# A hybrid decoder layer on 8 cores: where the sample keys are kept, how many value buffers there are, and two steps of the attention pipeline moved

### What is the reference?

```python
z = rms_norm(x, g_mix) @ w_in                  # 2048 -> b_gate|c_gate|h|q|k|v|gate_c|gate_a
u = c_gate * h_conv
conv_out = w[0]*u[t-2] + w[1]*u[t-1] + w[2]*u[t]
y_conv = (b_gate * conv_out) @ w_conv_out
# prompt attention: blocks of 128 queries, the block's keys and the block before
# sample attention: 8 new rows a sample, on its 128 cached keys and values and its own 8
s = q @ k.T * HEAD_DIM**-0.5 + bias
m = max(max(s), sink)
p = exp(s - m); p = p / (sum(p) + exp(sink - m))
attn = p @ v
h = x + (sigmoid(gate_c)*y_conv + sigmoid(gate_a)*(attn @ w_attn_out)) @ w_o
y = rms_norm(h + (silu(hn @ w_gate) * (hn @ w_up)) @ w_down, g_final)   # hn = rms_norm(h, g_ffn)
```

### What was edited?

All 16 samples' cached keys have places of their own, in the last 2 KB of weight slots 0 to 3, and are loaded between convolution loads 1 and 2. The first four of ten value buffers lie in the ends of slots 4 and 5, the rest where the key and value buffers were. The merge loads, which need whole slots, wait for the last sample step. A sample's weights are turned three steps after its keys, and its output comes four steps after. On ScalarE the copy of turned prompt weights stands ahead of the exponentials of the even slot (it was in the odd slot, behind them), and TensorE's output matmuls and ScalarE's copy of them come one pair earlier.

```diff
         ptq = at(13120, [256], BF16)
 
 
-        NKB, NVB = 3, 4
-        ckb = [at(KB(96) + i * 512, [256], BF16) for i in range(NKB)]
-        vsb = [at(KB(98) + i * 1024, [2, 2, 128], BF16) for i in range(NVB)]
+
+        NVB = 10
+        ckb = [at(W0 + q // 4 * 8192 + 6144 + q % 4 * 512, [256], BF16) for q in range(NSEQ)]
+        vsb = [at(W0 + (4 + i // 2) * 8192 + 6144 + i % 2 * 1024, [2, 2, 128], BF16) for i in range(4)]
+        vsb += [at(KB(96) + i * 1024, [2, 2, 128], BF16) for i in range(6)]
         kts = [at(KB(102) + i * 512, [2, 128], BF16) for i in range(2)]
         sbq = at(KB(103), [136], F32)
 
@@ -252,7 +254,7 @@
         v_cst = sem("v_cst")
         st_cst, st_kvo, st_win = sem("st_cst"), sem("st_kvo"), sem("st_win")
         p_l, v_t, v_m, a_e, v_r, v_n, p_t, a_p, p_o, a_o = (sem("at_" + n) for n in ("l", "t", "m", "e", "r", "n", "pt", "p", "po", "o"))
-        ld_k, ld_v = [sem(f"ld_k{i}") for i in range(NKB)], [sem(f"ld_v{i}") for i in range(NVB)]
+        ld_k, ld_v = sem("ld_k"), [sem(f"ld_v{i}") for i in range(NVB)]
         sp_b, sv_k, sv_t, sv_m, sv_p, sv_o, sa_e, sv_r, sv_n = (sem("sm_" + n) for n in ("b", "k", "t", "m", "p", "o", "e", "r", "n"))
         a_mg, v_mg = sem("a_mg"), sem("v_mg")
         h_in, v_wo = [sem(f"h_in{i}") for i in range(9)], sem("v_wo")
@@ -394,15 +396,12 @@
                     load(W_CONV + 2 * c + kh, w_in, kh * 1024, 8, CV0 + c * 384, 384)
 
             def cache_keys(q):
-                if q >= NKB:
-
-                    e.wait_ge(sp_b, q - NKB + 1)
-                e.dma_start(out=ckb[q % NKB], in_=ck[q]).then_inc(ld_k[q % NKB], 16)
+                e.dma_start(out=ckb[q], in_=ck[q]).then_inc(ld_k, 16)
 
             def cache_values(q):
                 if q >= NVB:
 
-                    e.wait_ge(sp_b, q - NVB + 4)
+                    e.wait_ge(sp_b, q - NVB + 5)
                 for u in range(2):
                     e.dma_start(out=vsb[q % NVB][:, :, u, u * 64:(u + 1) * 64],
                                 in_=cv[q].rearrange("p (i u d) -> p i u d", i=2, u=2)[:, :, u, :]).then_inc(ld_v[q % NVB], 16)
@@ -421,30 +420,34 @@
             for i in range(2):
                 e.memset(pbs[i].rearrange("p u k -> p (u k)"), 0.0).then_inc(g_z, 1)
                 e.memset(pq[i], 0.0).then_inc(g_z, 1)
-            for c in range(5):
-                conv_load(c)
+
+            conv_load(0)
+            conv_load(1)
+            for q in range(NSEQ):
+                cache_keys(q)
+            conv_load(2)
+            for i in range(4):
+                e.memset(vsb[i].rearrange("p i u c -> p (i u c)"), 0.0).then_inc(g_z, 1)
+            e.wait_ge(g_z, 12)
+            for q in range(4):
+                cache_values(q)
+            conv_load(3)
+            conv_load(4)
 
             e.wait_ge(v_t, 32)
-            for i in range(NVB):
+            for i in range(4, NVB):
                 e.memset(vsb[i].rearrange("p i u c -> p (i u c)"), 0.0).then_inc(g_z, 1)
             e.wait_ge(g_z, 8 + NVB)
-            for q in range(3):
-                cache_keys(q)
-            for q in range(4):
+            for q in range(4, NVB):
                 cache_values(q)
-            for q in range(3, 7):
-                cache_keys(q)
-                cache_values(q + 1)
             conv_load(5)
-            for q in range(7, 13):
-                cache_keys(q)
-                cache_values(q + 1)
+            for q in range(NVB, 15):
+                cache_values(q)
             conv_load(6)
-            for q in range(13, 16):
-                cache_keys(q)
-                if q + 1 < 16:
-                    cache_values(q + 1)
+            cache_values(15)
             conv_load(7)
+
+            e.wait_ge(sp_b, NSEQ + 4)
             for pair in range(8):
                 n = W_MRG + 3 * pair
                 load(n, w_in, 0, KC, GC0 + pair * 256, 256)
@@ -659,15 +662,16 @@
                     e.wait_ge(v_z, 2)
                     e.wait_ge(a_q, 32)
                     e.wait_ge(g_z, 8 + NVB)
-                q = v - 3
+                    e.wait_ge(ld_k, 16 * NSEQ)
+                q = v - 4
                 if 0 <= q:
                     e.wait_ge(sv_p, q + 1)
                 if 0 <= v - 1 < NSEQ:
                     e.wait_ge(sv_k, v)
                 if 0 <= v - 2 < NSEQ:
                     e.wait_ge(sv_t, v - 1)
-                if v >= 4:
-                    e.wait_ge(sv_o, v - 3)
+                if v >= 5:
+                    e.wait_ge(sv_o, v - 4)
                 if 0 <= q:
                     e.wait_ge(ld_v[q % NVB], 32 * (q // NVB + 1))
                     for i in range(2):
@@ -675,7 +679,7 @@
                             o = bank(7)[:, 392 + i * 32:424 + i * 32]
                             e.matmul(o, lhsT=vsb[q % NVB][:, i, u, :], rhs=q_cv(ptq[:, 0:128])[:, 4 * i:4 * i + 4, u, :], start=(u == 0), stop=False)
                             ins = e.matmul(o, lhsT=vz[:, 9, i, u, :], rhs=q_cv(ptq[:, 128:256])[:, 4 * i:4 * i + 4, u, :], start=False, stop=(u == 1))
-                q = v - 2
+                q = v - 3
                 if 0 <= q < NSEQ:
                     e.wait_ge(sv_n, 2 * q + 2)
                     e.transpose(out=bank16(7)[:, 256:384], in_=pq[q % 2], identity=ident_b)
@@ -690,9 +694,8 @@
                                            start=(i + u == 0), stop=(i + u == 2))
                 q = v
                 if q < NSEQ:
-                    e.wait_ge(ld_k[q % NKB], 16 * (q // NKB + 1))
                     for i in range(2):
-                        ins = e.transpose(out=bank16(7)[:, i * 128:(i + 1) * 128], in_=ckb[q % NKB][:, i * 128:(i + 1) * 128], identity=ident_b)
+                        ins = e.transpose(out=bank16(7)[:, i * 128:(i + 1) * 128], in_=ckb[q][:, i * 128:(i + 1) * 128], identity=ident_b)
                 ins.then_inc(sp_b, 1)
 
             for i in range(5):
@@ -705,9 +708,9 @@
                     if 0 <= s - 2 < NP:
                         turn(s - 2)
                 else:
-                    if s % 2 == 0 and 0 <= (s - 4) // 2 < NP // 2:
-                        output((s - 4) // 2)
-                    if 0 <= s - S0 < NSEQ + 3:
+                    if s % 2 == 1 and 0 <= (s - 3) // 2 < NP // 2:
+                        output((s - 3) // 2)
+                    if 0 <= s - S0 < NSEQ + 4:
                         sample(s - S0)
                 if t < NQS:
                     queries(1 + t // 5, t % 5)
@@ -941,19 +944,19 @@
                 if t >= NQS:
                     conv((t - NQS) // 13, (t - NQS) % 13)
                 if t % 2 == 0:
+                    if s % 2 == 1 and 0 <= (s - 3) // 2 < NP // 2:
+                        turned((s - 3) // 2)
                     if s < NP:
                         weights(s)
                 else:
-                    if s % 2 == 1 and 0 <= (s - 3) // 2 < NP // 2:
-                        turned((s - 3) // 2)
-                    if s % 4 == 2 and 0 <= (s - 6) // 4 < NP // 4:
-                        output((s - 6) // 4)
+                    if s % 4 == 1 and 0 <= (s - 5) // 4 < NP // 4:
+                        output((s - 5) // 4)
                     if 0 <= s - S0 - 1 < NSEQ:
                         sample(s - S0 - 1)
 
 
 
-            e.wait_ge(sp_b, NSEQ + 3)
+            e.wait_ge(sp_b, NSEQ + 4)
             for it in range(48):
                 n = G3[it % 3][1]
                 for j in range(2):
@@ -1191,12 +1194,14 @@
             def sample(v):
                 e.wait_ge(sp_b, v + 1)
                 if 0 <= v - 1 < NSEQ:
+                    if v >= 2:
+                        e.wait_ge(sv_n, 2 * v - 2)
                     e.tensor_tensor(out=sbq, in0=bank(7)[:, 256:392], in1=bias_s, op=ALU.add).then_inc(sv_t, 1)
                 if v < NSEQ:
                     e.tensor_copy(out=kts[v % 2].rearrange("p i k -> p (i k)"), in_=bank16(7)[:, 0:256]).then_inc(sv_k, 1)
-                if 0 <= v - 2 < NSEQ:
+                if 0 <= v - 3 < NSEQ:
                     e.tensor_copy(out=ptq, in_=bank16(7)[:, 256:512]).then_inc(sv_p, 1)
-                q = v - 3
+                q = v - 4
                 if 0 <= q:
                     e.tensor_copy(out=attnT[:, :, TP + q * 8:TP + q * 8 + 8],
                                   in_=bank(7)[:, 392:456].rearrange("p (m t) -> p m t", m=8)).then_inc(sv_o, 1)
@@ -1225,7 +1230,7 @@
                         scaled(s - 1)
                     if 0 <= s - S0 - 2 < NSEQ:
                         sample_scaled(s - S0 - 2)
-                elif 0 <= s - S0 < NSEQ + 3:
+                elif 0 <= s - S0 < NSEQ + 4:
                     sample(s - S0)
                 if t >= NQS:
                     conv((t - NQS) // 13, (t - NQS) % 13)
```

### What does the profiler show before the change?

How to read it: one execution, slowest core, us unless ns; L and a number is a source line. 1 busy time by engine, 2 the same in 40 slices (tenths; PEclk the granted TensorE clock), 3 DMA queues, 4 the chain that set the end, 5 groups by cost and what they waited for, 6 DMA issues and landing times.

```text
span 2088.0 us, 31583 instructions; the slowest of 8 cores (2077.4 to 2088.0 us)
## 1 busy us (share of the span) xinstructions
PE 1947.5 (93%) x12520; PEld 1021.6 (49%) x12520; DVE 734.1 (35%) x1416; ACT 363.0 (17%) x815; POOL 175.9 (8%) x192
## 2 busy tenths in 40 slices
PE   2599996799999999989799999999999999999998
PEld 2465554455555555534445454545454454545453
DVE  3424565564122222211511415151432415052427
ACT  2315443342111111100411000000000000000023
POOL 3100022201000000100000000000010000000000
PEclk9999998899999999999799999999999999999999
DMA  9727243456366555496633736354563745354424
GB/s 215 135 37 125 37 51 44 49 65 77 51 74 74 61 61 61 65 264 80 76 48 56 101 51 81 51 81 47 75 79 52 92 59 83 41 82 51 71 61 162
DMA packets 210312, 163.20 MB, mean 78 GB/s; under 512 B 15540, under 2 KB 194422, under 8 KB 206264
## 3 DMA queue, kind: packets, MB, share of 16 engines
q0 software_dynamic: 200448, 123.74, 47.1%
q1 hardware_dynamic: 9720, 37.43, 5.6%
HBM read 274.79 MB, written 14.03 MB: 138 GB/s over the span
## 4 chain that ended last, share of the span: by engine, by line
PE 86%; DMA 5%; DVE 4%; issue 3%; ACT 2%; SPq 0%; POOL 0%; DVEq 0%; ACTq 0%; POOLq 0%
PE psum L480 76%; PE psum L567 7%; DMA arena<-w_o 2%; DMA arena<-ck 1%; DMA arena<-x_ext 1%; DVE arena L1055 1%; DVE arena L1272 1%; ACT arena L918 1%; DMA arena<-hsel 1%; ACT arena L911 1%; PE psum L640 1%; PE psum L513 1%; PE psum L651 1%; PE psum L623 0%; DVE arena L1187 0%
## 5 line engine op out<-in xcount | busy, mean ns | idle before, releaser
L480 PE MATMUL psum<-arena 128*128 128x512 bf16 (+3 forms) x9744 | 1611.8, 328 | 8.2 <-DMA arena<-w_o 5.8
L480 PEld LDWEIGHTS psum<-arena 128*128 128x128 bf16 x9744 | 825.5, 98 | 792.7 <-issue 18.0
L1301 DVE TENSOR_TENSOR arena<-arena,psum 128x512 bf16<-128x512 f32 x132 | 73.2, 554 | 612.4 <-PE psum L480 612.4
L1307 DVE TENSOR_TENSOR arena<-arena,psum 128x512 f32<-128x512 f32 x360 | 246.5, 687 | 75.0 <-PE psum L480 74.3
L567 PE MATMUL psum<-arena 128*128 128x512 bf16 x1024 | 240.1, 383 | 0.0
L994 ACT ACTIVATE arena<-psum 128x512 f32<-128x512 f32 x132 | 64.8, 491 | 896.1 <-PE psum L480 896.1
L567 PEld LDWEIGHTS psum<-arena 128*128 128x128 bf16 x1024 | 96.8, 99 | 99.9 <-issue 3.3
L1246 DVE TENSOR_TENSOR arena<-arena,psum 128x512 f32<-128x512 f32 (+1 forms) x48 | 26.6, 554 | 251.6 <-PE psum L480 251.6
L963 ACT ACTIVATE arena<-psum 128x512 f32<-128x512 f32 (+1 forms) x96 | 47.2, 491 | 322.0 <-PE psum L480 321.3
L389 POOL DMA_DIRECT2D arena<-w_g x22 | 25.2, 1147 | 690.6 <-PE psum L480 690.6
L389 POOL DMA_DIRECT2D arena<-w_in x38 | 39.5, 1046 | 493.6 <-PE psum L480 373.3
(11 more groups left out here) (133 smaller groups left out, 749.1 us busy)
## 6 DMA issues: line engine op xcount, KB each, us to landing
arena<-w_in POOLq DMA_DIRECT2D x22, 1024.0 KB, 20.2
arena<-w_g POOLq DMA_DIRECT2D x22, 1024.0 KB, 13.3
arena<-w_u POOLq DMA_DIRECT2D x22, 1024.0 KB, 17.7
arena<-w_d POOLq DMA_DIRECT2D x22, 1024.0 KB, 8.8
arena<-x_ext SPq DMA_DIRECT2D x19, 1024.0 KB, 10.5
arena<-w_in POOLq DMA_DIRECT2D x16, 768.0 KB, 12.0
arena<-w_o POOLq DMA_DIRECT2D x8, 1024.0 KB, 31.9
y<-arena SPq DMA_DIRECT2D x8, 1024.0 KB, 4.0
```

The lines of the kernel that those rows point to most:

```text
L480: ins = e.matmul(out, lhsT=l, rhs=r, start=(k == 0), stop=(k == last))
L1301: e.tensor_tensor(out=guT[j % 2][:, mi, r0:r0 + n], in0=sgl[it % NSG][:, 0:n], in1=bank(gate_bank[it] + 1)[:, 0:n], op=ALU.mult).then_inc( ...
L1307: e.tensor_tensor(out=hs, in0=hs, in1=bank(down_bank[g]), op=ALU.add).then_inc(v_dn, 1)
```

### How fast was the old version?

| | before |
|---|---|
| time, median of 3 runs | 2091.23 us (2091.14 to 2091.29) |
| profiled execution: its time, span of the slowest core | 2089.55 us, 2088.0 us |
| spans of the 8 cores | 2077.4 to 2088.0 us |
| mean granted TensorE clock by core | 0.982 to 0.985 |
| TensorE matmul busy | 1947.5 us (93%) |
| VectorE busy | 734.1 us (35%) |
| ScalarE busy | 363.0 us (17%) |
| GpSimd busy | 175.9 us (8%) |

### What did the forecast say?

TensorE was taken to bound the stage from about 150 to 510 us; 22.5 + 5 + 5 + 4 = 36.5 us, less 3.5 for hidden waits, gave 33 us of gain: 2058 us, range 2050 to 2067.

### Faster or slower?

New time over old: 0.983, so faster.

| | before (same chip) | after |
|---|---|---|
| time, median | 2091.26 us | 2056.37 us |
| ratio, 95% interval | | 0.983, 0.9811 to 0.9849 |
| spans of the 8 cores | 2077.4 to 2088.0 us | 2046.4 to 2054.3 us |
| mean granted TensorE clock by core | 0.982 to 0.985 | 0.987 to 0.989 |
| TensorE matmul busy, slowest core | 1947.5 us (93%) | 1943.4 us (95%) |

The kernel is 34.9 us faster (2091.26 - 2056.37). The kernels ran on several chips, on which the kernel before took 2091.26 to 2092.53 us, so a difference of about 1 us between kernels of two chips says nothing.

A forecast was written before the change was run, and what follows sets the result against it.

The forecast's parts named there:

- The main cause, key waits: Sample stretch: TensorE's two waits for sample keys 7 and 13, 22.5 us together, both go with all keys loaded early.
- That deduction: Whole sum: 3.5 us taken off for other waits that the key waits hid, as VectorE catches up during them.
- The clock: Matmuls after the two key waits: no longer run at a lowered clock, 2.5 us a wait, 5 us in all.
- Value buffers: Sample stretch: ten value buffers keep the values far enough ahead of their use; no size of its own.
- The sample's turn a step later: Sample's weights turned one step later: two more half units of matmuls for them; 5 of 8.1 us of waits counted.
- ScalarE's copy ahead of the exponentials, output matmuls sooner: Prompt turn and outputs: the 14.5 us wait at the turn ends, output matmuls come two slots sooner; 4 us net.
- some 2 us at four places: Output matmuls: would wait some 2 us at four places where VectorE's convolution product is late and ScalarE's copy waits.
- The way to slower: Earlier output matmuls wait about 2 us at all 32 places, VectorE limits: about 2110 us; slower by over 0.2%: 0.02.

### Why was the prediction right in the sum and off in three of its terms?

The forecast was 2058 us, 33 us of gain; 34.9 us were measured.

**The main cause, key waits: right, 24 forecast, 26.0 measured.** TensorE had stopped twice, 22.5 us in all, for the cached keys of samples 7 and 13. Each stood in GpSimd's line behind 1.5 MB of convolution weights and took 13.3 and 12.7 us to land, where the median key took 2.4. With the new places and load order alone the kernel took 2066.56 us against 2092.53. Putting one key back behind one convolution load in the changed kernel, with that load held until the sample before was done, cost 13.0 us: a wait of 11.0 us, and a granted clock of 0.50 in the window where it ended. The forecast had 22.5 us of waits, 5 us of matmuls at that clock, and took off 3.5 us for other waits hidden under them. That deduction is the step that failed here: with the key waits gone, the wait at the prompt turn (14.5 us) and that at the sample's turn (8.0 us) stayed as they were, so nothing had been hidden. The clock was put too high: 26.0 us less 22.5 of waits leaves 3.5 for it, not 5.

**Value buffers: the forecast counted them among the reasons; with the keys early they are not one.** With four buffers in place of ten the kernel took 2055.33 us, the same.

**The sample's turn a step later: right in kind, undersized.** Of its 8.1 us of waits 5 were counted, for fear that VectorE would be the next limit. Without this step the changed kernel took 2065.67 us, so it is worth 9.3 us there; added ahead of the copy and the earlier outputs, it is worth 6.5 to 8.7. About the whole wait counted. In 310:360 us VectorE's busy time rose from 27.6 to 43.1 us of 50 and still left TensorE 49.3 busy. VectorE was busy for 86% of that stretch, and its idle 14% were enough.

**ScalarE's copy ahead of the exponentials, output matmuls sooner: mechanism right, oversized.** The forecast gave this 4 us net. Ahead of the step with the sample's turn it moved the kernel from 2066.56 to 2065.67 us, 0.9 us, less than the spread of the executions; added last, it is worth 1.5 to 3.7 us by two executions. It ends 14.5 us of waits at the turn, as said, and sets 13.6 us at the output matmuls in their place, four of them long (2.8, 2.8, 3.3 and 2.8 us), at the places where VectorE's convolution product is late. The forecast said some 2 us at four places. What it left out is the clock, on both sides: behind three of these waits eight matmuls took 2.65 to 3.10 us in place of 1.73, and before, behind a wait of 1.61 us at the turn, 80 narrow matmuls took 5.22 us in place of 3.48. With the copy left early and only the output matmuls moved a pair back, the kernel took 2039.37 us: the copy's new place is the good half of this part, worth 18.5 to 20.7 us by itself, and the outputs' earlier place costs 17.0 us.

**The sum held because the errors offset each other, which is luck:** +2 at the keys, +1.5 to +4.3 at the sample's turn, -0.3 to -3.1 at the copy. In one order of adding the parts the steps are 26.0, 0.9 and 9.3 us, 36.2 us in all from 2092.53 us; the changed kernel's own comparison, on another chip's executions, gives 34.9. The way to slower, new waits of 2 us at all 32 outputs, didn't occur: nine waits, four long. Its sum was wrong as well: 64 us of new waits against 33 gained make 2122 us, not about 2110.

The Trainium skill, TensorE: Matmul & The Clock Gate, "Part 1: The HAM clock gate", has the array at 1.2 GHz when cold and 2.4 GHz when warm. The rows agree: a granted clock of 0.50, the lower level, in the window where the wait for the key put back ended, and 3.27 us against 1.73 for eight matmuls of one form in the kernel before.

### What carries over to other kernels?

Where one engine issues both small late-needed loads and large ones, ask of each small load what stands ahead of it in the line, and when the line itself was let go: by the timeline of the kernel before, a buffer wait two entries ahead of the key had held the large load until just before. What the hold and the large load each cost alone was not run. When a wait is removed by moving its producer earlier, leave the consumer where it is until the trace shows the slack; here moving both traded 14.5 us for 13.6, and moving the producer alone gave 17.0 us more than moving both. Count a wait of TensorE with the slower matmuls behind it: 13.0 us for one of 11.0 us.

### What did the runs show of the hardware that was not expected?

Waits of about 3 us and less were followed by a lowered clock, but not each time. Of the four long waits at the outputs, the one near 296 us was followed by eight matmuls in 1.73 us, the other three by 2.65, 2.66 and 3.10 us. In the kernel before, a wait of 1.61 us at the turn was followed by 80 narrow matmuls in 5.22 us, which took 3.48 elsewhere, in a window with a granted clock of 0.83; another wait at the turn, of 1.7 us and ending at 469.2 us, was followed by eight wide ones in 1.73, at full speed. In the kernel with the outputs put later, whose waits in the stage were 0.8 us at most, no window of 10 us between 140 and 520 us of core 2 showed a granted clock under 1.00.
